# Hybrid decoder step: the gating product and part of the output projection in another place of TensorE's order, and loads on other queues

## The edit

TensorE's order: the four parts of the gating product, which stood behind the turn of the sample tile, now stand between the sample tile's steps, with the turn of the last prompt tile behind the first of them. The sum of squares follows the last sample product, and the first half of the output projection of two tiles follows that, with the turn of the sample tile in its middle. The banks change with it: the gating product uses ps0 to ps3, the sum ps5 and ps2, the turn of the sample tile ps4.

VectorE's order: the mask of the next tile comes ahead of the normalisation, the sample's first masks come two tiles earlier (behind prompt tile 2), and the gating steps stand between the state updates. ScalarE no longer issues the stores of the sample states, the late weights, g1b, x of the prompt and gffn. The stores and late weights are on SP, with the two slots of expert weights that share memory with y2 now behind glu_mix; g1b, gffn and x are on GpSimd, behind o_mm and glu_ss. y2 and sqy move to other places in memory.

```diff
-        y2 = v2(HT, SF, NT)
-        sqy = v2(HT + 2304, SF, NT)
+        y2 = [at(off, NT) for off in (EXT, EXT + NT, EXT + 2 * NT, TMP + 2048)]
+        sqy = v2(F_, SF, NT)
...
-                if n == GLU_PIECE + 2:
-                    sp.wait_ge(S["hs_out"], 16)
-                    sp.wait_ge(S["s0_out"], 32)
-                    sp.wait_ge(S["mix_tr"], TILES)
-                    pair_piece(2, 4)
-                    pair_piece(2, 5)
-            for k in range(4):
+            for half in range(2):
+                sp.wait_ge(*used_up(N0 - 4 + half))
+                pair_piece(0, half)
+                sp.wait_ge(S["s0_new"], half + 1)
+                sp.dma_start(o["hgrn_sample"][0, 4 * half:4 * half + 4].rearrange("b h k v -> k (b h) v"),
+                             S0[half].rearrange("k b h v -> k (b h) v")).then_inc(S["s0_out"], 16)
+            sp.wait_ge(S["s0_out"], 32)
+            sp.dma_start(gfin, a["norm_final"].unsqueeze(0).to_broadcast([P, D])).then_inc(S["late_in"], 16)
+            sp.dma_start(wgrp, a["moe_w_group"][0].rearrange("(p c) g -> p c g", c=KC)).then_inc(S["late_in"], 16)
+            for g in range(NG):
+                sp.dma_start(wrt[:, g], a["moe_w_router"][0, g].rearrange("(p c) e -> p c e", c=KC)).then_inc(S["late_in"], 16)
+            sp.wait_ge(S["hs_out"], 16)
+            sp.wait_ge(S["us_mm"], 8)
+            sp.wait_ge(S["mix_tr"], TILES)
+            sp.wait_ge(S["glu_mix"], 1)
+            pair_piece(2, 4)
+            pair_piece(2, 5)
+            for k in (2, 3):
                 sp.wait_ge(*used_up(N0 - 4 + k))
                 pair_piece(2 * (k // 3), k)
...
+            pool.wait_ge(S["ada_stored"], 128)
+            pool.wait_ge(S["o_mm"], TILES)
+            token_rows(pool, 2, g1b, S["bc_g1"])
+            pool.dma_start(gffn, a["norm_ffn"].to_broadcast([P, D])).then_inc(S["bc_g1"], 16)
+            pool.wait_ge(S["glu_ss"], 1)
+            for t in range(PT):
+                pool.dma_start(x[:, t, :], a["x_prompt"][0, t * P:(t + 1) * P, :]).then_inc(S["xr_in"], 16)
             pool.wait_ge(S["late_in"], 16 * (2 + NG))
...
-                if t == 0:
-                    act.wait_ge(S["written"], 64)
-                if t == PT:
-                    act.wait_ge(S["s_upd"], NCH)
-                    act.dma_start(o["hgrn_prompt"][0, 0].rearrange("h k v -> k h v"), Sr[NCH % 3]).then_inc(S["hs_out"], 16)
-                    for half in range(2):
-                        act.wait_ge(S["s0_new"], half + 1)
-                        act.dma_start(o["hgrn_sample"][0, 4 * half:4 * half + 4].rearrange("b h k v -> k (b h) v"),
-                                      S0[half].rearrange("k b h v -> k (b h) v")).then_inc(S["s0_out"], 16)
...
                 act.wait_ge(S["mix_tr"], t + 1)
-                act.copy(mixT[:, 0:H, t * P:t * P + r], ps[3].rearrange("p (c t) -> p c t", c=H)[:, :, 0:r])\
-                   .then_inc(S["mix_out"], 1)
-
-
-            act.wait_ge(S["s0_out"], 32)
-            act.dma_start(gfin, a["norm_final"].unsqueeze(0).to_broadcast([P, D])).then_inc(S["late_in"], 16)
-            act.dma_start(wgrp, a["moe_w_group"][0].rearrange("(p c) g -> p c g", c=KC)).then_inc(S["late_in"], 16)
-            for g in range(NG):
-                act.dma_start(wrt[:, g], a["moe_w_router"][0, g].rearrange("(p c) e -> p c e", c=KC)).then_inc(S["late_in"], 16)
-
-
-            def load_x(t):
-                src = a["x_prompt"][0, t * P:(t + 1) * P, :] if t < PT else a["x_sample"].rearrange("b t d -> (b t) d")
-                act.dma_start(x[0:ROWS[t], t, :], src).then_inc(S["xr_in" if t < PT else "xr_last_in"], 16)
-
-            act.wait_ge(S["ada_stored"], 128)
-            act.wait_ge(S["o_norm"], TILES)
-            token_rows(act, 2, g1b, S["bc_g1"])
-            for t in range(PT):
-                load_x(t)
-            act.dma_start(gffn, a["norm_ffn"].to_broadcast([P, D])).then_inc(S["bc_h2"], 16)
-
+                act.copy(mixT[:, 0:H, t * P:(t + 1) * P], ps[3].rearrange("p (c t) -> p c t", c=H)).then_inc(S["mix_out"], 1)
+
+            act.wait_ge(S["s_upd"], NCH)
+            act.dma_start(o["hgrn_prompt"][0, 0].rearrange("h k v -> k h v"), Sr[NCH % 3]).then_inc(S["hs_out"], 16)
 
             for m in range(SF):
                 act.wait_ge(S["glu_mm"], m + 1)
-                act.activation(y2[:, m, 0:TP], ps[2 + 2 * (m % 2)][:, :], ACT.Sigmoid, bias=prm[:, 8 + m:9 + m])
-                act.activation(y2[:, m, TP:NT], ps[3 + 2 * (m % 2)][:, 0:NS], ACT.Sigmoid, bias=prm[:, 8 + m:9 + m])\
+                act.activation(y2[m][:, 0:TP], ps[m % 2][:, :], ACT.Sigmoid, bias=prm[:, 8 + m:9 + m])
+                act.activation(y2[m][:, TP:NT], ps[2 + m % 2][:, 0:NS], ACT.Sigmoid, bias=prm[:, 8 + m:9 + m])\
                    .then_inc(S["glu_sig"], 1)
+            head_squares(PT)
             act.wait_ge(S["glu_rt"], 1)
...
+            act.wait_ge(S["mix_tr"], TILES)
+            act.copy(mixT[:, 0:H, TP:NT], ps[4][:, 0:H * NS].rearrange("p (c t) -> p c t", c=H)).then_inc(S["mix_out"], 1)
 
 
             act.wait_ge(S["glu_mix"], 1)
+            act.wait_ge(S["us_mm"], 8)
+            act.wait_ge(S["ada_stored"], 128)
             token_rows(act, 4, A2b, S["bc_h2"])
             token_rows(act, 3, B2b, S["bc_h2"])
-            load_x(PT)
+            act.dma_start(x[0:NS, PT, :], a["x_sample"].rearrange("b t d -> (b t) d")).then_inc(S["xr_last_in"], 16)
             token_rows(act, 5, g2b, S["bc_g2"])
...
-                if t + 1 < PT:
-                    mask(t + 1)
+                mask(t + 1)
                 norm_o(t)
-            mask(PT)
...
+                    sample_masks(0)
+
+            def state_update(half, h):
+
...
-                S0h = S0[half]
-                for h in range(H):
-                    dve.wait_ge(S["us_mm"], 4 * half + h + 1)
-                    link(tt(S0h[:, :, h, :], S0h[:, :, h, :],
-                            dls[:, h, 4 * half:4 * half + 4].unsqueeze(2).to_broadcast([P, 4, P]), ALU.mult))
-                    ins = tt(S0h[:, :, h, :], S0h[:, :, h, :], ps[6 + h % 2].rearrange("p (b v) -> p b v", b=4), ALU.add)
-                    if h < H - 1:
-                        ins.then_inc(S["s_upd"], 1)
-                ins.then_inc(S["s0_new"], 1)
+                dve.wait_ge(S["us_mm"], 4 * half + h + 1)
+                link(tt(S0h[:, :, h, :], S0h[:, :, h, :],
...
+            def glu_gate(m):
+
+                dve.wait_ge(S["glu_sig"], m + 1)
+                link(tt(y2[m], y2[m], uT[:, m, :], ALU.mult))
+                tt(sqy[:, m, :], y2[m], y2[m], ALU.mult).then_inc(S["glu_sq"], 1)
+
+            state_update(0, 0)
+            state_update(0, 1)
+            glu_gate(0)
+            state_update(0, 2)
+            state_update(0, 3)
+            sample_masks(1)
+            glu_gate(1)
+            state_update(1, 0)
+            state_update(1, 1)
+            glu_gate(2)
+            state_update(1, 2)
+            state_update(1, 3)
+            glu_gate(3)
             norm_o(PT)
-
-
-            for m in range(SF):
-                dve.wait_ge(S["glu_sig"], m + 1)
-                link(tt(y2[:, m, :], y2[:, m, :], uT[:, m, :], ALU.mult))
-                tt(sqy[:, m, :], y2[:, m, :], y2[:, m, :], ALU.mult).then_inc(S["glu_sq"], 1)
             dve.wait_ge(S["glu_ss"], 1)
-            dve.tensor_scalar(rsy[:, 0:TP], ps[6][:, :], 1.0 / DH, EPS, ALU.mult, ALU.add)
-            dve.tensor_scalar(rsy[:, TP:NT], ps[7][:, 0:NS], 1.0 / DH, EPS, ALU.mult, ALU.add).then_inc(S["glu_rt"], 1)
...
             dve.wait_ge(S["glu_rt"], 2)
             link(dve.reciprocal(rsy, rsy))
             for m in range(SF):
-                ins = dve.scalar_tensor_tensor(out=mixT[:, H + m, :], in0=y2[:, m, :], scalar=prm[:, 12 + m:13 + m], in1=rsy,
+                ins = dve.scalar_tensor_tensor(out=mixT[:, H + m, :], in0=y2[m], scalar=prm[:, 12 + m:13 + m], in1=rsy,
                                                op0=ALU.mult, op1=ALU.mult)
...
 
+            dve.wait_ge(S["late_in"], 16 * (2 + NG))
             dve.memset(RT["gl"], -1e30)
             link(dve.memset(RT["el"], 0.0))
...
             pe.wait_ge(S["proj_act"], 22)
             pe.wait_ge(S["proj_dve"], TILES)
-            for t in range(TILES):
+            def heads_within(t):
+
                 r = ROWS[t]
                 ob = ps[4 + t % 2]
                 pe.wait_ge(S["sc_mask"], t + 1)
...
+                return ob
+
+            def turn_mixed(t, bank):
+
+                r = ROWS[t]
                 pe.wait_ge(S["o_norm"], t + 1)
                 if t >= 1:
                     pe.wait_ge(S["mix_out"], t)
                 for h in range(H):
-                    ins = pe.transpose(ps[3][:, P * h:P * h + r], mtok[t % 2][0:r, P * h:P * (h + 1)], ident[0:r, 0:r])
+                    ins = pe.transpose(bank[:, r * h:r * (h + 1)], mtok[t % 2][0:r, P * h:P * (h + 1)], ident[0:r, 0:r])
                 ins.then_inc(S["mix_tr"], 1)
 
...
```

(52 more changed lines are left out.)

119 lines of the change are left out of this document (64 added, 55 removed).

## The computation

```python
def _layer(x, c, s_h, s_re, s_im, lb, p):
    ...
    o_h, s_h_new = _hgrn2_recurrence(q, heads(1.0 - f), heads(i_raw), heads(jnp.log(f)), s_h.astype(f32))
    o_h = (_rms(o_h) * p['hgrn_norm'].astype(f32).reshape(HGRN_HEADS, HGRN_DV)).reshape(bsz, t, D_HGRN)
    o_h = o_h * jax.nn.silu(g_raw.astype(f32))
    o_s, s_re_new, s_im_new = _s5_mixer(u, s_re, s_im, p)
    mix = jnp.concatenate([o_h, o_s], axis=-1).astype(x.dtype)
    x = x + (gate1[:, None, :] * jnp.einsum('bte,ed->btd', mix, p['w_out'])).astype(x.dtype)
    h = _adanorm(x, p['norm_ffn'], shift2, scale2)
    x = x + (gate2[:, None, :] * _hier_moe(h, p)).astype(x.dtype)
    return x, s_h_new, s_re_new, s_im_new

def _s5_mixer(u, s_re, s_im, p):
    ...
    y = jax.nn.gelu(y).reshape(bsz, t, D_SSM)
    y = y * jax.nn.sigmoid(jnp.dot(y, p['ssm_w_glu'].astype(f32)) + p['ssm_b_glu'].astype(f32))
    y = _rms(y) * p['ssm_norm'].astype(f32)
    return y, xs_re[:, -1], xs_im[:, -1]
```

## The kernel as it stood

| | |
|---|---|
| runs, us | 955.76, 957.45, 958.22 (median 957.45) |
| the profiled execution, us | 955.04 |
| its span, first to last instruction, us | 953.3 |
| mean granted TensorE clock | 0.858 of full speed |
| TensorE, VectorE, ScalarE, GpSimd busy, us | 724.4, 352.5, 204.6, 74.6 |
| DMA | 187.31 MB, mean 196 GB/s |

### One profiled run, no edit

How to read it: one execution, slowest core, us unless ns; L and a number is a source line. 1 busy time by engine, 2 the same in 40 slices (tenths; PEclk the granted TensorE clock), 3 DMA queues, 4 the chain that set the end, 5 groups by cost and what they waited for, 6 DMA issues and landing times.

```text
span 953.3 us, 8400 instructions
## 1 busy us (share of the span) xinstructions
PE 724.4 (76%) x3154; PEld 376.2 (39%) x3154; DVE 352.5 (37%) x892; ACT 204.6 (21%) x440; POOL 74.6 (8%) x128
## 2 busy tenths in 40 slices
PE   4489999957668997998599995695777757886900
PEld 2155665546453342775354433432322223232300
DVE  2293755645533235345425536211101111101167
ACT  2421314243433445111020102010101001100111
POOL 4001002020100001000010000100001100010000
PEclk9789999987758998699699998598788987889855
DMA  9941110042220125931397116379998999999662
GB/s 289 380 181 40 48 56 33 1 176 89 89 89 6 60 116 204 324 127 64 105 378 240 44 45 227 92 262 370 363 348 321 371 347 361 348 354 369 233 208 99
DMA packets 53474, 187.31 MB, mean 196 GB/s; under 512 B 7915, under 2 KB 12891, under 8 KB 45718
## 3 DMA queue, kind: packets, MB, share of 16 engines
q1 hardware_dynamic: 36614, 156.82, 43.8%
q10 hardware_dynamic: 11040, 18.73, 6.0%
q0 software_dynamic: 5776, 11.19, 3.7%
HBM read 176.83 MB, written 17.21 MB: 204 GB/s over the span
## 4 chain that ended last, share of the span: by engine, by line
PE 57%; DMA 17%; DVE 14%; ACT 5%; issue 4%; POOL 1%; ACTq 1%; SPq 0%; POOLq 0%; DVEq 0%
PE ps L1508 52%; DMA sb<-h_rows,sb 14%; DVE sb L915 9%; PE ps L1575 4%; DMA sb<-in_x_sample 1%; ACT sb L698 1%; POOL y_rows L542 1%; DVE sb L1485 1%; DMA sb<-in_ssm_b_im 1%; DVE sb L1501 1%; ACT sb L617 1%; DMA sb<-y_rows 1%; DMA out_hgrn_sample<-sb 1%; DVE sb L1211 0%; PE ps L1672 0%
## 5 line engine op out<-in xcount | busy, mean ns | idle before, releaser
L1508 PE MATMUL ps<-sb 128*64 128x512 f32 (+9 forms) x2738 | 657.8, 511 | 76.2 <-DVE sb L915 24.9
L1508 PEld LDWEIGHTS ps<-sb 128*128 128x128 f32 (+4 forms) x2738 | 318.3, 173 | 381.1 <-issue 328.9
L915 DVE TENSOR_TENSOR sb<-sb 128x16 f32<-128x16 f32 (+17 forms) x367 | 166.8, 497 | 113.9 <-ACT sb L698 58.1
L1575 PE MATMUL ps<-sb 128*128 128x128 f32 (+1 forms) x208 | 42.0, 369 | 77.9 <-DMA sb<-h_rows,sb 73.7
L915 DVE TENSOR_TENSOR sb<-ps,sb 128x256 f32<-128x256 f32 (+6 forms) x69 | 28.9, 440 | 156.5 <-ACT sb L867 118.0
L1575 PEld LDWEIGHTS ps<-sb 128*128 128x128 f32 (+1 forms) x208 | 35.1, 210 | 96.6 <-DMA sb<-h_rows,sb 85.2
L1485 DVE TENSOR_SCALAR sb<-ps,sb 128x512 f32<-128x512 f32 x16 | 12.0, 751 | 74.0 <-PE ps L1508 74.0
L1465 DVE COPY sb<-ps 128x512 f32<-128x512 f32 x16 | 11.0, 690 | 71.9 <-PE ps L1575 71.9
L542 POOL DMA_INDIRECT y_rows<-sb x16 | 16.3, 1019 | 260.6 <-DVE sb L1485 250.3
L698 ACT COPY sb<-ps 32x144 f32<-32x144 f32 x64 | 26.3, 412 | 34.6 <-PE ps L1508 33.2
L863 ACT COPY sb<-ps 128x512 f32<-128x512 f32 x16 | 9.4, 586 | 111.3 <-PE ps L1575 111.3
(11 more groups left out here) (226 smaller groups left out, 326.9 us busy)
## 6 DMA issues: line engine op xcount, KB each, us to landing
sb<-in_moe_w_gate SPq DMA_DIRECT2D x64, 512.0 KB, 12.1
sb<-in_moe_w_up SPq DMA_DIRECT2D x64, 512.0 KB, 13.2
sb<-in_moe_w_down SPq DMA_DIRECT2D x32, 1024.0 KB, 7.6
sb<-in_w_ada SPq DMA_DIRECT2D x12, 2048.0 KB, 7.8
sb<-in_w_in SPq DMA_DIRECT2D x5, 2048.0 KB, 18.3
sb<-in_w_ada_final SPq DMA_DIRECT2D x4, 2048.0 KB, 15.2
sb<-in_w_out SPq DMA_DIRECT2D x2, 2048.0 KB, 7.7
sb<-in_x_prompt SPq DMA_DIRECT2D x4, 512.0 KB, 10.3
```

The costliest lines, as they stand in the source:

```text
L915: return dve.tensor_tensor(out, x0, x1, op)
L1508: return pe.matmul(out, lhsT, rhs, start=start, stop=stop, skip_group_check=True)
L1575: ins = pe.transpose(banks[c // 4][:, P * (c % 4):P * (c % 4) + r], src[0:r, c:D:KC], ident[0:r, 0:r])
```

## On the chip

Faster: a run takes 1.6% less time than it did.

The changed kernel takes 942.24 us (median of 4 runs, 939.55 to 942.47) beside 957.84 for the kernel before (4 runs, one more than ahead of the prediction): a ratio of 0.9835, 95% interval 0.9814 to 0.9857. The forecast was 938.8, with a range of 934.5 to 947.0. The profiled execution took 942.13 us, span 940.4.

The account below looks back on a forecast made before the run. The chain of waits from 439 to 527 us runs through TensorE in pieces, with holes. Profiled 955.04 less 18.6 gives 936.4; the median of runs is 2.4 higher, so 938.8 us, range 934.5 to 947.

Parts of the forecast that it names:

- TensorE's work and its holes: TensorE from 439.04 to wo_mm = 1: 59.7 us without holes; with remaining waits 500.3 against 518.9, 18.6 us earlier.
- rival 2: Clock falls all the same; sample's second half and one gating pair at 1.2 GHz cost 4.6 us: 943.4; chance 0.05.
- Cover of the normalisation: Half the output projection keeps TensorE busy until 492.9; the normalisation chain ends at 487.6, with 5.3 us of cover.
- First masks: Sample's first masks moved into the recurrence: 3.2 us on VectorE, costed at 0, bound 0.5.
- ScalarE's issuing: The 8.5 us of load issue, 474.29 to 482.75, leaves ScalarE's path; sigmoids run 1 us behind each gating product.
- x on GpSimd's queue: x rows issued at 478.3, out by 481, needed at 500.3: cost 0, bounds 0 and 2.2 us.
- rivals 3 and 4: GpSimd's x loads: held by VectorE, 11 late, 950, chance 0.05; or too small a queue share, 29 lost, 968, 0.03.
- Scale and shift rows: A2b and B2b, issued at 487.6 together with 4 MB of expert weights, needed at 503.0: cost 0, range 0 to 11.
- Rival 1: Scale and shift rows late at VectorE's residual: 2 to 8 us lost, 941 to 947; chance 0.12.
- Later stages as a block: Four later token tiles (13.9 us each), router and expert loop start from TensorE's progress and move forward together.
- the 936 to 941.5 of the forecast: Whole kernel's time if the forecast holds, around 938.8 us; chance 0.73.

Follow-up runs that it names:

- gates behind: Changed kernel with all four gating products behind the sample's recurrence, on TensorE and VectorE alike: 951.28 us, ratio 0.9934 to the kernel before.
- Weights first: Changed kernel with SyncE's queue turned round, 4 MB of expert weights issued ahead of the router's weights and final gain: 939.03 us, ratio 0.9832.
- order alone: Changed kernel with the moved loads and the sample's stores back on ScalarE, the loads behind its copy of the turned sample tile: 958.56 us, ratio 1.0009.
- loads alone: Kernel before with only loads and stores moved: sample state stores and late weights on SyncE, the others on GpSimd: 954.14 us, ratio 0.9973.
- no cover: Changed kernel, but TensorE waits for glu_mix before the first half of the output projection: 952.57 us, ratio 0.9953.

## Review

### Why the prediction was right, point by point

*TensorE's work and its holes.* Right. From the third prompt tile's turn to wo_mm = 1 the kernel before takes 518.88 - 425.72 = 93.16 us, the changed one 501.51 - 427.19 = 74.32 (the chain of waits below): 18.84 gained where the sum had 18.6. The hole before the second heads was 0.69 (0.8). glu_mix came at 488.86, 1.26 later than forecast, in an execution that started 1.47 late. The clock stayed at 1.00: rival 2 fell here, and gates behind shows that it could have happened.

```profile
487.57 13.94 PE ps L1527 x32
501.52 0.03 issue
```

*Cover of the normalisation.* Right that it hides the chain. Without it 11.0 us of the 18.8 are lost, a number that the prediction had not worked out. What single experiments lose adds up to more than the gain, so these are not shares of it.

*First masks.* Right at 0, but the reason was not needed: there is nothing to hide by moving them.

*ScalarE's issuing.* The sum rightly did not add the 8.5 us as a gain of its own. What the prediction did not see is ScalarE's wait for the new states ahead of its squares, worth 2 to 3 us when only the loads move, and inside the 18.6 when both do.

*x on GpSimd's queue.* Right at 0, and rivals 3 and 4 fell: the four loads went out at 480.56, 0.53 us each, beside a VectorE that was busy 8.07 of 10 us, and landed in 7.4.

```profile
480.56 2.10 POOL L504 DMA_DIRECT2D sb<-in_x_prompt  x4 [11.17 <-PE ps L1527]
```

But the prediction stopped at what the move costs. Left on ScalarE, behind a copy that the new order puts at 487.5, x alone costs 9.6 us and all loads cost 18.8. The Trainium skill (DMA: Bandwidth & Descriptors, Issuing engines are not separate DMA queues) says that spreading loads over engines only saves the time of issuing. Here the two orders differ in more than that: in when the issuing engine gets to the load, 480.56 or some 487, and in what stands behind it. How much an earlier place in ScalarE's own order would have saved is open.

*Scale and shift rows.* Right at 0, by a wrong step in between: the weights did not start at 487.6 with them but at 494.35. Weights first shows that the 0 holds with them 2 us behind glu_mix too. Rival 1 is what happens with x on ScalarE (9.6 us, where it had 2 to 8).

*Later stages as a block.* If a term was mis-sized, it is this one. The stretch gained 18.8 us, but by the medians the kernel gained 15.6 and, run again, 17.1. The token tiles' matmuls stay 13.90 us long (with the turn the tiles are 14.6 apart; the prediction took the 13.9 for the distance), but the router's logits, counted as unchanged, took 8.72. That is 1.7 us more than in the first profile before, and 0.3 more than in the second. The rest of the distance between 938.8 and 942.24 is the spread of the executions, on either side: medians of 942.24 and 939.88 for one kernel. So 942.24 lies just outside the 936 to 941.5 of the forecast, among the times of rival 1, whose cause the trace rules out; the second run lies inside.

The decomposition is the main finding: order alone, with the loads behind ScalarE's copy, 0 (1.0009), loads alone 0.3%, both 1.7%. Each half removes waits that the other half would put back.

### What to carry to other kernels

A chain of waits names what ended last, not what its removal is worth: of 13.9 us of store and issuing on it, 3 were to be had, since TensorE had other work right beside them. When an order is tightened, ask at which moment each engine will now reach its loads, and what else begins to load at that moment; a queue that was early enough in the old order need not be so in the new one. And cost every cover by taking it away, since a rest of TensorE can be paid twice: here 8.73 us as a hole and 2.29 as a slower clock behind it.

### What the runs showed of the hardware

Short copies on GpSimd, which read and write on-chip memory, end with VectorE's instruction beside them where that reads both its operands from there, while GpSimd's counters (IOTA, which read nothing) do not wait. GpSimd's rows of the changed kernel, and VectorE's beside them:

```profile
504.92 0.16 POOL L506 IOTA sb<- 128x32 int32 x1 [22.26 <-DMA sb<-in_moe_w_router]
...
505.33 1.21 POOL L508 COPY sb<-sb 128x32 f32<-128x32 f32 x1
...
507.40 1.06 POOL L516 CAST sb<-sb 128x5 f32<-128x5 int32 x1
```

```profile
505.24 1.23 DVE L1294 SCALAR_TENSOR_TENSOR sb<-sb 64x1024 f32<-64x1024 f32 x1
...
507.12 1.28 DVE L1329 SCALAR_TENSOR_TENSOR sb<-sb 128x1024 f32<-128x1024 f32 x1
```

Beside an operation of VectorE that reads PSUM (509.59 to 510.87) a CAST took 0.21 us, and so it is with the loads alone, where VectorE is busy 0.27 of 3 us:

```profile
487.18 0.20 POOL L506 COPY sb<-sb 128x32 f32<-128x32 f32 x1
...
488.24 0.19 POOL L514 CAST sb<-sb 128x5 f32<-128x5 int32 x1
```

The Trainium skill (SBUF — State Buffer, two separate sides) tells of a port pair that one of the two engines holds for a whole instruction; these rows agree for the copies. Its warning about loads that GpSimd issues is hardly tested by x: the four went out in 480.56 to 482.66, and up to 482.06 VectorE's operations read PSUM.

The clock, which is 2.4 GHz at 1.00 and 1.2 at 0.50, came down in no cover while TensorE rested (0.75 in 480 to 485, then 0.50) and in gates behind among short rests (0.56 in 450 to 455). After the 2.3 us before the router it stayed at 1.00 in some executions, and in others it fell to 0.50 for some 3 us when the logits had already begun (0.60 in 558 to 559 and 0.50 in 559 to 561 of the changed kernel). What decides between the two is open.
